# A two-layer decoder trunk: rotations one step later, two first halves of down projections together, x loads behind them

**Trace summary.** How to read it: one execution, slowest core, us unless ns; L and a number is a source line. 1 busy time by engine, 2 the same in 40 slices (tenths; PEclk the granted TensorE clock), 3 DMA queues, 4 the chain that set the end, 5 groups by cost and what they waited for, 6 DMA issues and landing times.

```text
span 3717.7 us, 57968 instructions; the slowest of 8 cores (3694.8 to 3717.7 us)
## 1 busy us (share of the span) xinstructions
PE 3313.2 (89%) x15640; PEld 1458.5 (39%) x15640; DVE 2166.8 (58%) x3013; ACT 1945.0 (52%) x3798; POOL 1479.8 (40%) x1631
## 2 busy tenths in 40 slices
PE   5498889879989989989998998999998999898999
PEld 2143334324434434433444434443443444343444
DVE  4376383643856738374683855647286583736554
ACT  2456265543644836555482654646465373655543
POOL 2748533454342623233262451423245162332332
PEclk8799999989999999999999999999999999999999
DMA  7579743785454433333443433333344443333344
GB/s 210 182 246 309 254 148 133 248 303 180 144 167 141 151 123 119 104 119 127 138 153 142 144 135 111 120 120 123 128 143 146 141 143 135 109 110 118 117 139 142
DMA packets 176121, 573.09 MB, mean 154 GB/s; under 512 B 20546, under 2 KB 28738, under 8 KB 169666
## 3 DMA queue, kind: packets, MB, share of 16 engines
q1 hardware_dynamic: 166594, 535.83, 43.8%
q10 hardware_dynamic: 9216, 33.56, 2.4%
HBM read 498.93 MB, written 70.39 MB: 153 GB/s over the span
## 4 chain that ended last, share of the span: by engine, by line
PE 62%; DVE 14%; issue 9%; ACT 6%; DMA 5%; POOL 3%; ACTq 0%; DVEq 0%; SPq 0%; POOLq 0%
PE psum L737 22%; PE psum L752 16%; PE psum L721 3%; DVE agv L1178 3%; PE psum L702 3%; DVE acc L1135 3%; PE psum L710 3%; PE psum L763 3%; PE psum L834 2%; DVE fxn L1090 2%; PE psum L792 2%; POOL actb L1380 1%; PE psum L694 1%; ACT ra L975 1%; PE psum L812 1%
## 5 line engine op out<-in xcount | busy, mean ns | idle before, releaser
L737 PE MATMUL psum<-fxn,wup 128*128 128x512 bf16 x6144 | 1391.1, 383 | 69.7 <-DVE agv L1182 32.4
L737 PEld LDWEIGHTS psum<-fxn,wup 128*128 128x128 bf16 x6144 | 600.6, 99 | 834.3 <-issue 148.4
L996 ACT ACTIVATE agv<-psum,ffnc 128x512 f32<-128x512 f32 x768 | 590.3, 782 | 470.0 <-PE psum L737 400.7
L752 PE MATMUL psum<-actb,wd 128*128 128x512 bf16 x3072 | 725.3, 391 | 45.7 <-POOL actb L1380 37.6
L1178 DVE SCALAR_TENSOR_TENSOR agv<-psum,ffnc,agv 128x511 f32<-128x511 f32 x768 | 570.6, 743 | 196.5 <-ACT tails_f L1000 177.2
L1182 DVE SCALAR_TENSOR_TENSOR agv<-psum,ffnc,agv 128x510 f32<-128x510 f32 x768 | 574.5, 748 | 81.6 <-DVE agv L1178 2.3
L1380 POOL TENSOR_TENSOR actb<-agv 128x512 bf16<-128x512 f32 x384 | 511.8, 1345 | 163.9 <-ACT agv L1011 123.6
L1082 DVE TENSOR_TENSOR h<-psum,h 128x512 f32<-128x512 f32 x256 | 176.8, 691 | 533.9 <-PE psum L752 357.5
L752 PEld LDWEIGHTS psum<-actb,wd 128*128 128x128 bf16 x3072 | 296.1, 100 | 461.3 <-issue 150.1
L1366 POOL TENSOR_TENSOR agv<-agv,hal 128x4 f32<-128x4 f32 x288 | 67.4, 234 | 756.1 <-DVE agv L1178 719.0
L1258 POOL TENSOR_SCALAR xt<-h,gains_s 128x512 f32<-128x512 f32 x48 | 90.7, 1890 | 484.1 <-ACT lrstd L865 239.5
(11 more groups left out here) (111 smaller groups left out, 3736.2 us busy)
## 6 DMA issues: line engine op xcount, KB each, us to landing
wup<-w_up_b SPq DMA_DIRECT2D x336, 512.0 KB, 3.5
wd<-w_down_b SPq DMA_DIRECT2D x112, 768.0 KB, 4.9
stage<-w_up SPq DMA_DIRECT2D x48, 1024.0 KB, 10.2
w_up_b<-wup SPq DMA_DIRECT2D x48, 512.0 KB, 10.8
stage<-w_down SPq DMA_DIRECT2D x32, 768.0 KB, 8.8
lw<-w_in_b SPq DMA_DIRECT2D x77, 256.0 KB, 2.8
lw<-w_gate_b SPq DMA_DIRECT2D x77, 256.0 KB, 4.0
lw<-w_out_b SPq DMA_DIRECT2D x56, 352.0 KB, 6.1
```

What stands on the lines that cost most here:

```text
L737: i = pe.matmul(bk, w[:, k, g, :], f_xn[:, k, :], start=k == 0, stop=k == KD - 1)
L752: i = pe.matmul(ps[b], wd_s[n % 2][:, k, :], actb[:, k, :], start=k == 0, stop=k == NPAIR - 1)
L996: act.activation(out=acc[:, g, :], in_=ps[b], func=AF.Identity, bias=ffnc[:, l, ch, 3:4], scale=ffnc[:, l, ch, 2:3]).then_inc(facc_full)
```

**Old kernel.**

- median of 3 runs: 3725.38 us (3719.61 to 4017.09)
- the profiled execution's own time: 3719.23 us
- its span (slowest core): 3717.7 us; cores 3694.8 to 3717.7 us
- busy share of the span: TensorE 89%, VectorE 58%, ScalarE 52%, GpSimd 40%
- chain of waits, by engine: TensorE 62%, VectorE 14%, issue 9%, ScalarE 6%, DMA 5%
- costliest lines of TensorE: up projections (L737) 1391.1 us, down projections (L752) 725.3 us
- granted TensorE clock, mean: 0.956 to 0.961 on the eight cores

**Reference program.**

```python
for layer in range(2):
    if layer == 0:
        h = h + recurrent_block(rms_norm(h, a_norm), ...)      # Griffin block, RG-LRU scan
    else:
        h = h + swa_layer(rms_norm(h, b_norm), k_sh, v_sh, positions, ...)
    h = h + conv_ffn(rms_norm(h, f_norm[layer]), ...)          # in both layers
    if layer == 0:
        k_sh, v_sh = shared_kv(h, ...)

def conv_ffn(hn, w_up, conv_w, conv_b, w_down):                # 1024 -> 2 x 3072 -> 1024
    gate, val = split(causal_depthwise_conv(hn @ w_up, conv_w, conv_b), 2)
    return (gelu(gate) * val) @ w_down

def swa_layer(hn, k, v, positions, w_q, q_norm, sinks, w_o):   # 16 heads of 64, window 128
    q = rope_partial(rms_norm(hn @ w_q, q_norm), positions)    # k likewise, once
    return banded_sink_attention(q, k, v, sinks) @ w_o
```

**Patch.** In attention's head each rotation moves to the front of a later step, the third query projection moves into the lead in its place, and the mean square of n = 1 takes bank 7 instead of 6. In the down projections the first two steps are ordered first half 0, first half 1, second half 0, second half 1. The x loads move from shortly behind the last activation to just ahead of the third down projection.

```diff
         return ([("proj", s, t, n)] if n < NCH else []) + ([("ms", s, t, n - 1)] if 0 <= n - 1 < NCH else []) + (
             [("rot", s, t, n - 2)] if 0 <= n - 2 < NCH else [])
     plan[-1] = [("rope", s, t), ("proj", s, t, 0), ("vproj", s, t), ("proj", s, t, 1), ("ms", s, t, 0), ("ms", s, t, 1),
-                ("proj", s, t, 2), ("rot", s, t, 0)]
-    for i in range(9):
-        plan[i] = chain(3 + i)
+                ("proj", s, t, 2), ("proj", s, t, 3), ("ms", s, t, 2)]
+    for i in range(1, 10):
+        plan[i] = [("rot", s, t, i - 1)] + chain(3 + i)[:2 if i <= 5 else 1 if i == 6 else 0]
...
             elif ffn:
-                order.append(("down0", s, l, t, step - NPAIR))
+                first, second = {NPAIR: (("down0", 0), ("down0", 1)), NPAIR + 1: (("down", 0), ("down", 1))}.get(
+                    step, (("down0", step - NPAIR), ("down", step - NPAIR)))
+                order.append((first[0], s, l, t, first[1]))
                 order += plan.get(step + 0.5, [])
-                order.append(("down", s, l, t, step - NPAIR))
+                order.append((second[0], s, l, t, second[1]))
...
             if nxt[0] == "r" and k > 0:
-                at = max(i for i, u in enumerate(order) if u[0] == "gelu")
-                order.insert(at + 4, ("xload", nxt[1], nxt[2]))
+                order.insert(order.index(("down0", s, l, t, 2)), ("xload", nxt[1], nxt[2]))
...
             elif kind == "ms":
                 _, s, t, n = u
-                bk = take(6, u)
+                b = 7 if n == 1 else 6
+                bk = take(b, u)
                 pe.wait_ge(qsq_full, nth[("proj", s, t, n)] + 1)
-                pe.matmul(bk, bones_bf, head_s[n % 5]["qsq"], start=True, stop=True).then_inc(bank_full[6])
+                pe.matmul(bk, bones_bf, head_s[n % 5]["qsq"], start=True, stop=True).then_inc(bank_full[b])
```

**Estimate beforehand.** The prediction took the kernel to be bound by TensorE, busy 89% of the span. Its terms, 16 + 5 + 12 = 33 us off 3725, gave 3692 us, range 3665 to 3722.

**Outcome.** Change in run time: -0.24%.

The changed kernel takes 3709.24 us (median of 8 runs, 3706.39 to 3717.98) against 3718.61 us before; the ratio is 0.9976, with a 95% interval of 0.9965 to 0.9987. That is about 9 us less, where 33 us less was forecast, counted from 3725 us, the median of the three runs seen by then. Some executions of every kernel were slower, with a lower granted clock on the cores of one die or of both; the ratios and intervals leave these out, and so do the times given for the experiments and the cores whose rows are shown.

A forecast was written before the change was run, and what follows sets the result against it.

The forecast's parts named there:

- The new wait for weights: Down projections: the third tile's load, hidden by only one half of 2.76 us, makes TensorE wait 2.1 us in nine stages, 19 us.
- The wait for activations: Down projections: a second first half put ahead covers 2.76 us of TensorE's wait in each of about nine stages, about 24 us.
- Counting the order as zero: Down projections: about 24 us of covered activation waits, offset by 19 us of weight waits and slow halves; nothing counted.
- slow halves: Down projections: a half projection after a wait can take 4.45 us instead of 2.76, eating the rest of the order's gain.
- the earlier first up projection: Attention head, eight times: half the first up projection pair moves ahead of the old 4.58 us wait; 2 us each, 16 us.
- the last rotation: Attention head: eight waits on the last rotation's eviction, about 1 us each, should go, as VectorE has three more steps; 5 us.
- The x loads, 12 us: Three attention stages: ScalarE's wait for the last activation no longer stands ahead of exponentials; 4 us each, 12 us.
- The strongest way to no gain: Down projections: weight waits with slow halves after cost 4 us in nine stages more than they give; time stays 3722 us.

**Why the forecast of 33 us was too much.**

The forecast added up 21 us from attention's head, nothing from the new order of halves and 12 us from the x loads. Measured were 9 us, and two causes have to be kept apart.

Against the forecast, what is missing is the head. With its part alone the kernel took 3715.14 us against 3716.38 us before (ratio 1.0003, interval 0.998 to 1.0026), so the 21 us are not there. The order, counted as zero, lost about 8.6 us more: alone it took 3726.81 us (ratio 1.0023, interval 1.0012 to 1.0034).

Against what the change can give, the cause is the number of weight buffers. The new order takes about 14 us off TensorE's wait for the last activations (37.6 to 23.3 us) and puts 18 us on its wait for the third tile of down-projection weights (5.4 to 23.6 us). That tile's load can start only when projection 0 has ended, and one half projection of 2.76 us, not a whole one, now hides it. With a third buffer the full change took 3675.20 us, 34 us less than with two; the third buffer alone gave about 5 us.

- **The new wait for weights** was forecast, at 2.1 us in nine stages, 19 us; 18 us more were measured. Its make-up was missed: about 2 us or less in the stages without x loads, and 5.6 to 6.6 us on one core, 3.6 to 4.4 us on the slowest, in the three recurrent stages where the x loads go out just ahead of the weights. With the x loads held back until the third projection had ended, a wait of 6.57 us became 1.95 us and the time 3702.38 us.
- **The wait for activations** was to fall by 24 us in nine stages, a whole half projection each. It fell by 14 us. In one recurrent stage the last activation's product came 12.4 us after the first matmul of the down projections instead of 11.5, so 0.9 us of the 2.76 us was given back. The traces show what is different there, though no run isolates it. VectorE's last scan of the recurrent block stood behind its addition of projection 0; now that addition comes a step later, the scan runs during the last four multiplications on GpSimd, and these took 6.77 us instead of 5.84.
- **Counting the order as zero**, a gain against weight waits and slow halves, was the right mechanism and the wrong size: a loss of about 8.6 us.
- **The head, 16 us for the earlier first up projection and 5 us for the last rotation,** is the step that failed, and within it the last rotation. The front went as argued: in one stage the 4.58 us wait became 2.2 us of waits on the normalised chunks, and over the kernel 32 us of such waits (seven heads, not the eight of the forecast) became 15 us more on the chunks. But the last rotations, which were to lose 5 us of waits (called about 1 us each, 0.6 by the forecast's own sum), gained 14: from 9.6 us to 23.6 us in 16 pieces, two in each head. The reason given, that VectorE would have three more steps with taps and rotations, was turned the wrong way. Those steps hold four taps of 0.75 us and 1.5 us of rotation on VectorE against 3.62 us and one short matmul on TensorE, so VectorE falls behind. With two more banks for rotations their waits vanished and 20 us of waits on taps came in their place, at the same ratio of 0.9976. With the mean squares' waits (10.5 to 5.0 us) the rows still leave some 9 us fewer waits in the head; the time of the head alone does not show them, and why is open.
- **The x loads, 12 us,** were not run alone. In the traces the wait for probabilities fell from 21.8 to 17.0 us and its longest from 6.3 to 2.4 us, while it stayed at 24.2 and 6.3 us with the order alone, and at 21.8 and 6.3 us with the head alone. By difference of the ratios (0.9976, less the head's 1.0003 and the order's 1.0023) they would be worth 0.5%, about 18 us, with an uncertainty of some 10 us, if the parts add up. So the direction is well supported and the size is open.

The strongest way to no gain in the forecast, weight waits that cost 4 us in nine stages more than they give, named the mechanism that the runs found for the order, at 36 us instead of 8.6; that the head could give nothing was not among the rivals.

**What to carry to other kernels.**

Moving work ahead to cover one wait also takes away the cover of whatever was loaded behind it: ask for each buffer when it comes free under the new order, how long its load takes to land, and what else is on the DMA engines at that moment. Where the answer is too late, try another buffer together with the new order; here the change with two buffers gave 9 us, the third buffer alone about 5 us, both together about 41 us. Before spreading work over later steps of a second engine, add up that engine's time in those steps: here a wait taken away from the engine that was ahead came back at the next bank that the two share.

**What the runs showed of the hardware.**

A load of 768 KB of weights let TensorE go on 5.2 us after its issue with no x load ahead of it, and 10.2 us after it when four x loads of 512 KB each had been issued 0.8 us before from another engine's queue. The Trainium skill, page "DMA: Bandwidth & Descriptors", section "Issuing engines are not separate DMA queues", says that DMAs issued by different engines run on the same 16 DMA engines and interleave; the two waits of 1.85 and 6.57 us agree.

Matmuls behind these waits were slow too. In the stage with x loads, waits of 1.74, 1.76 and 0.84 us with one matmul between them were followed by 13 matmuls in 4.39 us, at a granted clock of 0.67; the 33 before the waits took 7.28 us at 1.00, from which 13 can be estimated at 2.9 us. Behind the wait of 6.57 us the granted clock was 0.50, the lower of the two levels (1.2 and 2.4 GHz), for the next 3.57 us. Behind the wait of 1.85 us in the other stage it was 1.00. So in the stage with x loads these waits cost more than their own rows.

A multiplication on GpSimd (128x512) that started during a scan on VectorE took 2.2 us, the others next to it 1.3 us. In the same recurrent stage there was one such multiplication before the change and two after it.
